# A new order for VectorE and ScalarE while the first feed-forward tiles of an encoder step are computed

**Profiler page.** One profiled execution on the slowest core, in us unless ns is written; L12 is line 12 of the kernel. 1 busy time (PEld: TensorE's weight loads), 2 busy tenths in 40 slices (PEclk: granted clock), 3 DMA queues, 4 the chain that ended last, 5 costly groups with the idle time before them and its releaser, 6 DMA issues.

```text
span 1777.6 us, 33634 instructions
## 1 busy us (share of the span) xinstructions
PE 1723.5 (97%) x13928; PEld 1649.1 (93%) x13928; DVE 1117.7 (63%) x2340; ACT 705.1 (40%) x1234; POOL 21.6 (1%) x22
## 2 busy tenths in 40 slices
PE   7999999999998999999999999999999989999996
PEld 7899889998898999999999988899889989999996
DVE  5675776544478658558566666745444884784764
ACT  4311445433344325335432134544333552452442
POOL 0100000000000000000001000000000000000000
PEclk9999999999999999999999999999999999999998
DMA  5322134223222323323332222242231223332332
GB/s 197 94 68 79 67 91 139 85 81 115 82 80 79 99 88 105 98 85 107 106 136 72 61 88 72 92 143 84 90 118 60 84 87 92 95 103 88 96 107 74
DMA packets 52638, 168.37 MB, mean 95 GB/s; under 512 B 6920, under 2 KB 9992, under 8 KB 51976
## 3 DMA queue, kind: packets, MB, share of 16 engines
q1 hardware_dynamic: 52488, 166.23, 30.0%
HBM read 155.02 MB, written 11.15 MB: 93 GB/s over the span
## 4 chain that ended last, share of the span: by engine, by line
PE 82%; DVE 10%; ACT 3%; issue 3%; DMA 0%; SPq 0%; DVEq 0%; ACTq 0%
PE proj L933 16%; PE proj L935 15%; PE proj L936 15%; PE proj L871 7%; PE proj L873 7%; PE proj L872 7%; PE work L1129 2%; PE work L1145 2%; DVE w_lo L1451 2%; PE work L1116 1%; PE proj L923 1%; PE work L976 1%; PE proj L924 1%; PE proj L925 1%; DVE s_a L1866 1%
## 5 line engine op out<-in xcount | busy, mean ns | idle before, releaser
L935 PE MATMUL proj<-xn_lo,w_hi 128*128 128x272 f32 x1376 | 372.9, 289 | 0.0
L936 PE MATMUL proj<-xn_hi,w_hi 128*128 128x272 f32 x1376 | 372.1, 289 | 0.0
L933 PE MATMUL proj<-xn_hi,w_lo 128*128 128x272 f32 x1376 | 295.8, 297 | 15.6 <-DVE w_lo L1427 9.5
L935 PEld LDWEIGHTS proj<-xn_lo,w_hi 128*128 128x128 f32 x1376 | 261.3, 190 | 0.0
L936 PEld LDWEIGHTS proj<-xn_hi,w_hi 128*128 128x128 f32 x1376 | 260.7, 189 | 0.0
L1451 DVE TENSOR_TENSOR w_lo<-raw,w_hi 128x1024 fp32r<-128x1024 f32 (+1 forms) x197 | 236.6, 1203 | 37.2 <-ACT w_hi L1189 36.0
L1189 ACT ACTIVATE w_hi<-raw 128x1024 fp32r<-128x1024 f32 (+1 forms) x197 | 202.0, 1033 | 134.2 <-PE proj L936 133.3
L933 PEld LDWEIGHTS proj<-xn_hi,w_lo 128*128 128x128 f32 x1376 | 216.7, 190 | 21.6 <-DVE w_lo L1427 9.5
L1538 DVE TENSOR_TENSOR xT<-xT,proj 128x272 f32<-128x272 f32 x160 | 62.8, 434 | 226.8 <-PE proj L936 226.8
L935 PE MATMUL proj<-hid_lo,w_hi 128*128 128x272 f32 x704 | 189.5, 288 | 0.0
L936 PE MATMUL proj<-hid_hi,w_hi 128*128 128x272 f32 x704 | 189.2, 288 | 0.0
(11 more groups left out here) (328 smaller groups left out, 3439.8 us busy)
## 6 DMA issues: line engine op xcount, KB each, us to landing
raw<-in_weights SPq DMA_DIRECT2D x270, 512.0 KB, 3.6
out_k_fm<-kh SPq DMA_DIRECT2D x8, 272.0 KB, 2.1
out_y_fm<-y SPq DMA_DIRECT2D x8, 272.0 KB, 2.4
m_in<-in_mem SPq DMA_DIRECT2D x2, 1024.0 KB, 7.9
bias<-in_bias SPq DMA_DIRECT2D x2, 1024.0 KB, 6.8
out_p_att_v<-vtok_a SPq DMA_DIRECT2D x8, 256.0 KB, 2.0
out_mk_fm<-mkT SPq DMA_DIRECT2D x8, 256.0 KB, 3.8
xkT<-in_mem_kT SPq DMA_DIRECT2D x8, 256.0 KB, 3.2
```

Source lines behind the costliest of these rows:

```text
L933: mm(pb[h][:, 0:HALF], wl, xh[:, a:b], start=first, stop=False)
L935: mm(pb[h][:, 0:HALF], wh, xl[:, a:b], start=False, stop=False)
L936: last = mm(pb[h][:, 0:HALF], wh, xh[:, a:b], start=False, stop=final)
```

**Starting point.**

- time, median of 3 runs: 1777.95 us (1776.99 to 1779.02)
- the profiled execution: 1779.38 us, span 1777.6 us, mean granted TensorE clock 0.99
- TensorE (PE) busy: 1723.5 us
- VectorE (DVE) busy: 1117.7 us (63%)
- ScalarE (ACT) busy: 705.1 us (40%)
- DMA: 168.37 MB, mean 95 GB/s

**Task.**

```
xn = rmsnorm(x, g_ffn)
x = x + (jax.nn.silu(xn @ w_gate) * (xn @ w_up)) @ w_down
```

**Patch.** The order of the steps from the first gate tile to the first pair is written anew.

- A tile's steps are now: first part, `hi` of the unit three on (for up 2: `s_hi` a), second part, `lo` of the unit two on, then the steps of a table `behind`, by tile, and for an up tile last a step of its own, `hid_lo`, which was part of `evacuate`.
- Gate 0 gets `hi` of up 1 (`len(units) + 2`), and `b_norm`, `b_sum` and `b_hi` of k = 0.
- `s_sum` of the first pair moves behind up 2, `s_lo` a behind gate 3. `s_hi` c and `s_lo` c stay inside up 3, `s_hi` b behind it.
- `b_hi` and `b_lo` are laid out by k first, so one k's seven rows are contiguous. The products read the same 272-column rows.
- A wait of VectorE for the last `co` tile ahead of `b_lo` 0 is dropped; ScalarE's `b_hi` 0, for which `b_lo` 0 waits, still has it.

```diff
@@ -282,7 +282,8 @@
         first_c = q["c"] + q["lo_c"]
         if first["fresh"]:
             steps[at + 1:at + 1] = first_c
-        steps[at:at] = q["sum"] + q["a"] + ([] if first["fresh"] else first_c)
+        else:
+            steps[at:at] = q["sum"] + q["a"] + first_c
         steps.extend(q["b"] + ([] if first["fresh"] else q["d"]))
         for p in run:
             q = prepared(p + 1)
@@ -300,9 +301,11 @@
         steps.extend([("s_hid", run[-1]), ("s_hid_hi", run[-1]), ("s_hid_lo", run[-1])])
 
     g0 = tile("gate", 0)
-    steps.extend([g0[0], *ahead(), ("norm_sum", 2), g0[1], ("norm", 2), g0[2], ("b_norm", 0)])
-    spread = [("b_sum", 0), ("b_norm", 1), ("b_lo", 0), ("b_sum", 1), ("b_norm", 2), ("b_lo", 1), ("b_sum", 2), ("b_norm", 3), ("b_lo", 2),
-              ("b_sum", 3), ("b_lo", 3)]
+    steps.extend([g0[0], *ahead(), ("norm_sum", 2), g0[1], ("norm", 2), ("hi", len(units) + 2), g0[2], ("b_norm", 0), ("b_sum", 0), ("b_hi", 0)])
+    p = len(pairs)
+    behind = {("up", 0): [("b_lo", 0), ("b_norm", 1), ("b_sum", 1), ("b_hi", 1)], ("gate", 1): [("b_norm", 2)],
+              ("up", 1): [("b_lo", 1), ("b_sum", 2), ("b_hi", 2)], ("gate", 2): [("b_lo", 2), ("b_norm", 3), ("b_sum", 3), ("b_hi", 3)],
+              ("up", 2): [("s_sum", p)], ("gate", 3): [("s_lo", (p, "a")), ("b_lo", 3)]}
     for f in range(N_FF):
         ms = range(f * HID, min(FT, (f + 1) * HID))
         plain = [(kind, m) for m in ms if m < PLAIN_FF for kind in ("gate", "up")][f == 0:]
@@ -310,14 +313,11 @@
             two = tile(kind, m)
             n = len(units) - 1
             early.add(n)
-            ahead_of = n + 2 if left > 1 else None
-            for part in range(2):
-                steps.append(two[part])
-                if ahead_of:
-                    steps.append((("hi", "lo")[part], ahead_of))
-                if spread:
-                    what, k = spread.pop(0)
-                    steps.extend([(what, k), ("b_hi", k)] if what == "b_sum" else [(what, k)])
+            next_hi = [("hi", n + 3)] if left > 2 else [("s_hi", (p, "a"))] if left == 2 else []
+            steps.extend([two[0], *next_hi, two[1]] + ([("lo", n + 2)] if left > 1 else []))
+            steps.extend(behind.get((kind, m), []))
+            if kind == "up":
+                steps.append(("hid_lo", m))
         pair_run([m for m in ms if m >= PLAIN_FF])
         residual(DOWN[f])
...
-        b_hi = region("b_hi", [P, 7, KH, HALF], F32R, at=-front)
-        b_lo = region("b_lo", [P, 7, KH, HALF], F32R, at=b_words - front)
+        b_hi = region("b_hi", [P, KH, 7, HALF], F32R, at=-front)
+        b_lo = region("b_lo", [P, KH, 7, HALF], F32R, at=b_words - front)
...
-                                mm(o, wl, b_hi[:, x, k, :], start=start and k == 0, stop=False, skip_group_check=not start)
-                                mm(o, wh, b_lo[:, x, k, :], start=False, stop=False, skip_group_check=not start)
-                                last = mm(o, wh, b_hi[:, x, k, :], start=False, stop=k == KH - 1, skip_group_check=not start)
+                                mm(o, wl, b_hi[:, k, x, :], start=start and k == 0, stop=False, skip_group_check=not start)
+                                mm(o, wh, b_lo[:, k, x, :], start=False, stop=False, skip_group_check=not start)
+                                last = mm(o, wh, b_hi[:, k, x, :], start=False, stop=k == KH - 1, skip_group_check=not start)
...
-                            af(b_hi[:, :, j, :], b_new[j % 2][:, 0:7, :], ACT.Copy).then_inc(S.b_hi_s, 1)
+                            af(b_hi[:, j], b_new[j % 2][:, 0:7, :], ACT.Copy).then_inc(S.b_hi_s, 1)
...
-                            hidden_lo(j)
...
+                        elif kind == "s_sum":
+                            sum_weights(j)
                         elif kind == "b_lo":
-                            if j == 0:
-                                tile_full(dve, l, "co", KT - 1)
                             dve.wait_ge(S.b_in, j + 1)
                             dve.wait_ge(S.b_hi_s, j + 1)
-                            v.tensor_tensor(b_lo[:, :, j, :], b_new[j % 2][:, 0:7, :], b_hi[:, :, j, :].bitcast(F32), ALU.subtract).then_inc(S.b_lo_s, 1)
-                        elif kind == "s_sum":
-                            sum_weights(j)
+                            v.tensor_tensor(b_lo[:, j], b_new[j % 2][:, 0:7, :], b_hi[:, j].bitcast(F32), ALU.subtract).then_inc(S.b_lo_s, 1)
...
+                        elif kind == "hid_lo":
+                            hidden_lo(j)
```

**After the run.** The kernel now needs 0.51% less time.

The changed kernel takes 1768.94 us (median of 6 runs, 1767.13 to 1770.31), the kernel of before 1778.14 in the runs beside it: a ratio of 0.9949, with a 95% interval from 0.9936 to 0.9962. Forecast were 1770.3 in a range from 1766.0 to 1773.5, with 1767.9 for the case in which the clock stays up. A second series on another occasion gave 1769.04 against 1776.96, 0.9954 (0.9941 to 0.9966). The profiled run took 1770.31 us, with a span of 1768.5.

A forecast was written before the change was run, and what follows sets the result against it. VectorE was taken to limit the stretch up to the first pair. Each layer gains 5.0 us, loses 1.6 to the clock, 0.4 of it hidden: 3.8. So 1777.95 - 2 x 3.8 = 1770.3 us, range 1766.0 to 1773.5.

The forecast's parts named there:

- its four waits: VectorE's waits for `hid_hi` of up 0, 1, 2 and for the last `b_hi`: 1.01, 0.72, 0.72, 1.93, together 4.4 us.
- The sum of 40.15 us: VectorE's steps from gate 0's to up 3's evacuation without waits, putting the latter at 557.45 instead of 561.97.
- (b): First pair: the second product waits 0.6 us for its low part, ready at 557.57 against 556.95.
- (c): First pair: the third product waits 1.9 us for ScalarE's `s_p1`, queued behind up 3's `hid_hi` and role b's `hi`.
- (d): First pair: the seventh product waits 0.3 us for `s_c22`, which VectorE reaches at 566.8.
- The clock: Behind the first pair's 1.9 us wait, a 3.4 us fall in both layers, costing 1.6 each, 0.4 hidden; chance 0.42.
- rival A: Clock stays at full behind the new waits: 5.0 us a layer, 1767.9 us; chance 0.38 including a fall in one layer.
- the nearest row: Old trace at 912.87: TensorE waited 1.78 us, then the clock was 0.5 for 3.4 us; basis of the forecast fall.
- B: Clock stays down twice as long behind the first pair's wait: gain 2.2 us a layer, 1773.5 us; chance 0.10.
- C: No gain within the bound: VectorE's four waits return at 0.7 to 1.0 each and (c) grows; 1776.5 us; chance 0.06.
- D: Slower: the four `b_lo` (and `b_hi`) take longer in their new layout beside TensorE's reads; 1782.3 us; chance 0.04.
- The slack that I gave ScalarE's `hi`: Plain tiles: `hi` ahead of Silu and `hid_hi` finds its tile ended; otherwise up to 1.04 us a tile.

The follow-up runs named there:

- the one added operation: Changed kernel plus one unused VectorE operation (0.64 us) behind gate 1's low part in each layer; 1770.16 us, ratio 0.9952.
- the layout run: Changed kernel with `b_hi` and `b_lo` laid out as before, so only the order is new; 1768.21 us, ratio 0.9946.
- the pair freed: Changed kernel with `s_hi` b, `s_p1`, `s_hi` d ahead of up 3's `hid_hi`, and its `hid_lo` behind `s_lo` b and d; 1763.22 us, ratio 0.9923.
- `s_c22` moved: The pair freed, plus `s_c11` and `s_c22` ahead of pair 1's role a low part in each layer's first pair; 1765.56 us, ratio 0.9933.

**Why the prediction was right, and where it wasn't.**

**VectorE limits, and its four waits are the gain.** Right. The sum of 40.15 us from gate 0's evacuation to up 3's is 40.17 in the trace (520.28 to 560.45), with no wait, and the one added operation showed up in the time in full.

**TensorE's steps.** The plain tiles ended as worked out: a new wait of 0.30 by its start before gate 2, none before up 3, pair 0 at 49.4 on the table's clock. The second product waited 0.65 by its start against 0.6, the third 1.87 against 1.9, the seventh 0.15 against 0.3. Pair 1 was put at 62.8 and came at 62.86.

**Which wait matters** was put less well. The sum added the waits (b), (c) and (d) as three prices. They give the right end, but (c) is no price of its own: with it gone, (d) takes its place to 0.05 us. What sets the end is VectorE's order up to `s_c22`, and two waits in it, 0.72 and 0.22, for the two ScalarE operations that (c) had named only as links of ScalarE's chain; the 566.8 of (d) holds these waits without saying so. Adding up the waits of an engine that doesn't limit finds the time of the order as it is, not what each wait would give if removed.

**The clock** is the step that failed. I put a fall of 3.4 us behind the wait of 1.9 in both layers, at 1.6 us each less 0.4 hidden. In both profiles of the changed kernel it read 1.00 there, in both layers, so rival A's mechanism happened: 10.3 us between the stretches of the kernel of before and the changed one, against A's 10.0 and the forecast's 7.6. The size of a fall was right: lengthened by 0.7 us the wait brought 3.4 us at 0.5 and 2.0 us in all. What the nearest row couldn't give was the place of the edge. At the pair, waits of 1.6 behind 0.5 brought no fall (ten times in five profiles) and waits of 2.3 behind 0.5 one each (twice). In front of the matmul of the row at 912.87, 1.8 brought a fall in two profiles of two (the kernel of before, and `hid_lo` back in its old place), and 1.1 to 1.6 none in the others. But the kernel of before with `hid_lo` alone moved has 2.5 followed by 1.2 with none, in both layers. The length of a wait alone doesn't decide; what else does, these runs leave open. The page "TensorE: Matmul & The Clock Gate" of the Trainium skill warns in "Why this matters for your kernels" only of longer gaps. The changed kernel agrees with it; with 2.3 us, and with 1.78 at 912.87, the clock fell at gaps shorter than it warns of.

**The median** then came 1.4 us below the forecast and 1.0 above A's 1767.9. The stretches alone gave A's gain, the medians 9.2 us in the first series and 7.9 in the second. The difference is of the size of one fall of the clock, and falls elsewhere differ between profiles (below); that they are its cause is likely, not shown. That the number came close to a forecast whose two falls did not happen is luck.

**The rivals.** B and C did not occur. For C the prediction took TensorE's busy share. The section that it named of the Perfetto Trace Analysis page of the Trainium skill, "Identifying the Most-Contended Engine", judges TensorE's headroom by MFU (its arithmetic against the peak) and by the busy share of weight loads instead; the latter is 93% here, which puts TensorE first all the same. In this stretch the full engine was VectorE, and its waits were the gain. D's place was tested by the layout run: `b_lo` took 2.13 us in both layouts. The slack that I gave ScalarE's `hi` held, but its other side was larger than the 1.04 a tile that I gave it: without the third tile of lead VectorE waits 1.35 to 1.47 us four times a layer, and the new order is worth nothing.

**What to carry to other kernels.**

Judge an order by the engine that is full in that stretch, not over the span: VectorE at 63% overall was full for 42 us twice, and a return trip to ScalarE in the middle of a tile cost it as much as an operation (0.72 us against 0.64). When something that the full engine produces is early enough, move the steps that wait for another engine behind those that don't, and check that the other engine's inputs get the lead that the new order asks for. And don't price a wait by its length before asking which order stands behind it.

**What the runs showed of the hardware.**

The clock falls in places where nothing was changed, and not in the same ones in the profiles of different kernels (the two of the changed kernel have the same two falls). The changed kernel's windows, in the first a stretch in which the kernel of before had 1.00:

```profile
146.00:149.00 3.00, 3.00 (x15) 2.88 (x14) 0.16 (x1) 0.28 (x1) 0.00 (x0) 0.50 0.00 0
911.00:915.00 4.00, 4.00 (x34) 4.00 (x33) 2.56 (x16) 3.49 (x5) 0.00 (x0) 1.00 1.02 389
1013.00:1016.00 3.00, 3.00 (x16) 3.00 (x15) 0.00 (x0) 0.00 (x0) 0.00 (x0) 0.50 0.00 0
```

The fall behind 912.87 is gone at 911 to 915: the wait in front of it was 1.1 us here instead of 1.78. Each such fall is 1.5 us of the span: at 146 us the changed kernel's distance to the kernel of before goes from 1.5 to 3.0 us. In the fastest profile, the one of the pair freed, neither place has a fall; at the second:

```profile
1005.00:1012.00 7.00, 7.00 (x58) 6.38 (x57) 1.21 (x6) 0.64 (x3) 0.00 (x0) 1.00 0.22 75
```

Executions of one kernel differ too: with `s_c22` moved, 1762.99 us came at a mean clock of 0.995 and 1767.27 at 0.993. So a run's time can carry one or two falls, 1.5 to 3 us, that lie outside the edited stretch, and the distance between two matmuls around the edit, which repeated to 0.05 us, tells more.
